# A hybrid decoder layer on eight cores: another order of the projection groups, attention heads beside weight-only steps, gate arithmetic in columns

## The diff under test

The order of the main groups becomes fox values, RG input, the two mLSTM pairs, fox keys. Fox values use all eight PSUM banks at once, one chunk of weights against both halves of x. RG's weights are laid out so that one channel tile's weights are in two chunks, which are freed as soon as that tile is done. The sum of squares of x comes from a second, token-major copy of x. The gate logits are computed with the high and low part of their weights side by side in one stationary operand, transposed at once, and all their later arithmetic is done in tiles with tokens on the partitions. Attention heads stand beside 44 steps that need only the own block (part of rg_gate, fox_gate, w_ple, w_out), and these chunks come through the main ring. Of w_gate, eight chunks are loaded behind w_out's last, and eight more behind those. The products of the layer are the same, but for one of the three parts of the gate logits' product.

```diff
-ALL_GROUPS = ("rg_x", "fox_v", "fox_k", "ml_a", "ml_b")
-OWN_GROUPS = ("fox_q", "fox_gate", "ml_q", "rg_gate", "ml_o", "ml_gate")
-TAIL = [("w_out", r, h) for r in range(8, 12) for h in range(2)] + [("w_gate", r, h) for r in range(4, 8) for h in range(2)]
-LATE = [("w_gate", r, h) for r in range(4) for h in range(2)]
-OWN_STEPS = [("in", g, k) for g in range(len(OWN_GROUPS)) for k in range(KD)]
-OWN_STEPS += [("ple", h, k) for h in range(2) for k in range(KP)]
-OWN_STEPS += [("w_out", r, h) for r in range(8) for h in range(2)]
-BESIDE = {1: (0, 8, 15, 3, 0), 2: (8, 16, 9, 3, 3), 3: (24, 24, 1, 2, 3), 4: (ACT_HI, OWN_TAIL - ACT_HI, 14, 3, 0)}
+ALL_GROUPS = ("fox_v", "rg_x", "ml_a", "ml_b", "fox_k")
+OWN_GROUPS = ("ml_q", "fox_q", "ml_o", "ml_gate", "rg_gate", "fox_gate")
+TAIL = [("in", 4, k) for k in range(4, KD)] + [("in", 5, k) for k in range(KD)] + [("ple", h, k) for h in range(2) for k in range(KP)]
+TAIL += [("w_out", r, 1) for r in (8, 9)] + [("w_out", r, 0) for r in (8, 9)]
+TAIL += [("w_out", r, h) for r in (10, 11, 0, 1, 2, 3, 4, 5) for h in range(2)]
+TAIL += [("w_out", r, h) for h in range(2) for r in (6, 7)]
+N_TAIL = len(TAIL)
+TAIL += [("w_gate", r, h) for r in (2, 6, 3, 7) for h in range(2)]
+LATE = [("w_gate", r, h) for r in (0, 4, 1, 5) for h in range(2)]
+OWN_STEPS = [("in", g, k) for g in range(4) for k in range(KD)] + [("in", 4, k) for k in range(4)]
+BESIDE = [("own", O_RG + j) for j in range(4)] + [("tail", n) for n in range(N_TAIL)]
+SCORES_AT = (7, 10, 13, 16, 19, 22, 25, 28)
...
             for k in range(KD):
-                pe.wait_ge(s_xh, k + 1)
-                pe.wait_ge(s_mh, k + 1)
-                for u in range(RG_T):
-                    wc = slice(u * P, (u + 1) * P)
-                    mm(RG_BANK[u][:, :], main_h[k][:, wc], xh[:, k, half(0)], start=(k == 0), stop=False)
...
+                for h in range(2):
+                    blocks = range(4 * h, 4 * h + 4)
+                    pe.wait_ge(s_xh, 2 * k + h + 1)
+                    pe.wait_ge(s_mh, k + 1)
+                    for b in blocks:
+                        mm(V_BANK[b], xh[:, k, b * P:(b + 1) * P], main_h[k][:, :], start=(k == 0), stop=False)
+                    pe.wait_ge(s_xl, 2 * k + h + 1)
+                    pe.wait_ge(s_msp, k + 1)
+                    for b in blocks:
+                        mm(V_BANK[b], xl[:, k, b * P:(b + 1) * P], main_h[k][:, :], start=False, stop=False)
+                        last = mm(V_BANK[b], xh[:, k, b * P:(b + 1) * P], main_l[k][:, :], start=False, stop=(k == KD - 1))
...
+            def rg_step(u, k):
+                c, h = divmod(u, 2)
+                n = KD + 2 * c + k // 4
...
+            def gate_rows():
+                pe.wait_ge(s_wg, 3)
+                pe.wait_ge(s_rr, 2)
+                pe.wait_ge(s_vs, 6)
+                for h, bank in enumerate((pC, pV)):
+                    for k in range(KD):
+                        mm(bank[0:96, :], wg[:, k, :], xh[:, k, half(h)], start=(k == 0), stop=False)
+                        last = mm(bank[0:96, :], wg[:, k, :], xl[:, k, half(h)], start=False, stop=(k == KD - 1))
+                    last.then_inc(s_g, 1)
-            pe.wait_ge(s_wg, 2)
-            for h, bank in enumerate((pO, pT)):
-                pe.wait_ge(s_zx, 3 + h)
-                for k in range(KD):
-                    last = step(bank[0:GATES, :], wg_h[:, k, :], wg_l[:, k, :], xh[:, k, half(h)], xl[:, k, half(h)],
-                                k == 0, k == KD - 1)
-                last.then_inc(s_g, 1)
...
+            phase(1, None, {
+                3: [lambda: rstd_rows()],
+                16: [lambda: gate_rows()],
+                18: [lambda: rg_gates(0, 0)],
+                20: [lambda: rg_gates(0, 1)],
+                22: [lambda: gate_columns()],
+                35: [lambda: gate_sums()],
+                43: [lambda: gate_maxima()],
+                50: [lambda: rg_gates(1, 0)],
+                54: [lambda: rg_gates(1, 1)],
+                58: [lambda: gate_spread()],
             })
...
+            extra = {KD * (b + 1) + 7: [lambda b=b: k_transposes(b)] for b in range(NB - 1)}
+            extra[3] = [lambda: state(1, OWN - 1)]
+            extra[7] = [lambda: inter(1, (s_ins, 2))]
+            phase(4, range(NB), extra)
+
+            extra = {6: [lambda: ml_y_transposes()], 5: [lambda: k_transposes(NB - 1)], 20: [lambda: rg_gate_transposes()],
+                     29: [lambda: fox_y_transposes(0)], 38: [lambda: fox_y_transposes(1)]}
+            for h, i in enumerate(SCORES_AT):
+                extra.setdefault(i, []).append(lambda h=h: scores(h))
+                extra.setdefault(i + 3, []).append(lambda h=h: probs_transposes(h, 0))
+                extra.setdefault(i + 3, []).append(lambda h=h: probs_transposes(h, 1))
+                extra.setdefault((*SCORES_AT, i + 4)[h + 1] + 1, []).append(lambda h=h: fox_head(h))
+            for i in range(N_BESIDE):
+                for job in extra.get(i, ()):
+                    job()
+                beside(i)
+            for i in range(N_BESIDE, N_BESIDE + 4):
+                beside(i)
```

More of the change, by code:

```diff
@@ L102, in main_freed @@
     if n >= N_MAIN:
-        return "tail", n - N_MAIN + 1
-    return ("unit", KD * (g + 1)) if k == KD - 1 else ("step", (KD - 1) * g + k + 1)
+        i = n - N_MAIN
+        return ("last", TAIL_LAST[i]) if i in TAIL_LAST else ("tail", i + 1 - sum(1 for j in TAIL_LAST if j < i))
+    if g == 0:
+        return ("unit", KD) if k == KD - 1 else ("step", k + 1)
+    if g == 1:
+        return ("unit", KD + k + 1) if k % 2 else ("step", KD - 1 + k // 2 + 1)
+    return ("unit", KD * (g + 1)) if k == KD - 1 else ("step", KD - 1 + RG_T + (KD - 1) * (g - 2) + k + 1)
 def own_freed(j):
@@ L126, in load_order @@
         for i in range(NB * KD):
[L127 to L134, removed]
+            unit, k = divmod(i, KD)
+            if g == 1 and unit % 2 and k in (3, 7):
+                order.append(("main", KD + unit - 1 + k // 4 + RING))
+            if g > 1 and unit == NB - 1:
+                order.append(("main", KD * g + k + RING))
+            if i in OWN_AT[g]:
+                order.append(("own", OWN_AT[g][i] + OWN_RING))
+    for i, (kind, n) in enumerate(BESIDE):
+        if (kind, n) == ("tail", N_TAIL - RING):
+            order += [("late", n) for n in range(len(LATE))]
+        order.append(("main", N_MAIN + n + RING) if kind == "tail" else ("own", n + OWN_RING))
+    order += [("main", N_MAIN + n + RING) for n in range(N_TAIL, len(TAIL))]
     return [(kind, n) for kind, n in order if n < {"main": N_MAIN + len(TAIL), "own": len(OWN_STEPS), "late": len(LATE)}[kind]]
@@ L343, in load @@
                         count, value = main_freed(n - RING)
-                        sp.wait_ge({"unit": s_mu, "step": s_ms, "tail": s_ts}[count], value)
+                        sp.wait_ge({"unit": s_mu, "step": s_ms, "last": s_tu, "tail": s_ts}[count], value)
                     sp.dma_start(main_raw[n % RING][:, :], source((kind, n))).then_inc(l_main[n % RING], 16)
@@ new lines, in beside @@
+                last.then_inc(s_tu if n in TAIL_LAST else s_ts, 1)
+            def rg_step(u, k):
+                c, h = divmod(u, 2)
+                n = KD + 2 * c + k // 4
+                if h == 0 and k % 4 == 0:
+                    pe.wait_ge(s_msp, n + 1)
+                if k == 0:
+                    pe.wait_ge(*((s_vs, u + 1) if u < 2 else (s_zx, u - 1)))
+                hi, lo = slot(("main", n))
+                wc = slice(k % 4 * P, (k % 4 + 1) * P)
+                last = step(pA[h][:, :], hi[:, wc], lo[:, wc], xh[:, k, half(h)], xl[:, k, half(h)], k == 0, k == KD - 1)
+                if k == KD - 1:
+                    last.then_inc(s_mu, 1)
+                elif h and k == 3:
+                    last.then_inc(s_ms, 1)
@@ L480, in main @@
             def main(g, unit, k, b):
-                n, u = KD * g + k, NB * g + unit
+                n = KD * g + k
                 if unit == 0:
@@ new lines, in rg_gate_transposes, with fox_y_transposes @@
+            def rg_gate_transposes():
+                pe.wait_ge(s_og, 3)
+                pe.wait_ge(s_ple, 1)
+                for i in range(4):
+                    last = tp(pO[:, i * P:(i + 1) * P], mg_t[:, i * P:(i + 1) * P], ident)
+                last.then_inc(s_rgt, 1)
+            def fox_y_transposes(r):
+                pe.wait_ge(s_fo, 3 * r + 3)
+                if r:
+                    pe.wait_ge(s_yl, 3)
+                for i in (2 * r, 2 * r + 1):
+                    last = tp(pV[:, i * P:(i + 1) * P], fox_o[:, i * P:(i + 1) * P], ident)
@@ L716, in _ @@
             }
             for b in range(OWN - 1):
-                extra.setdefault((b + 2, 6), []).append(lambda b=b: state(1, b))
-            phase(4, before, extra)
-            def tail(i):
-                pe.wait_ge(s_msp, N_MAIN + i + 1)
-                return slot(("main", N_MAIN + i))
-            def tail_out(i):
```

(171 more changed lines are left out.)

1250 lines of the change are left out of this document (570 added, 680 removed).

## The computation

```python
D_MODEL, SEQ, PLE_DIM = 1024, 1024, 256       # BATCH = DEPTH = 1
RG_WIDTH = 512; FOX_HEADS, FOX_HEAD_DIM = 8, 64; ML_HEADS, ML_HEAD_DIM, ML_CHUNK = 4, 128, 128

def rglru(xr, conv_w, conv_b, wa, ba, wx, bx, lam):       # causal conv of 4 taps, then a recurrence
    xc = conv4(xr, conv_w) + conv_b
    r = sigmoid(blockdiag(xc, wa) + ba); i = sigmoid(blockdiag(xc, wx) + bx)
    log_a = -8.0 * r * softplus(-lam)
    a = exp(log_a); b = sqrt(-expm1(2 * log_a)) * (i * xc)
    return scan(h = a * h + b)

def forgetting_attention(q, k, v, f_logit, b_f, q_g, k_g):
    qh, kh = rmsnorm(heads(q), q_g), rmsnorm(heads(k), k_g)
    c = cumsum(log_sigmoid(f_logit + b_f))
    s = qh @ kh.T * scale + c[q] - c[k]       # causal mask
    return softmax(s) @ heads(v)

def mlstm(q, k, v, i_logit, f_logit, o_logit, b_i, b_f):  # chunkwise, stabilised: per chunk
    num = w_inter * (q @ C) + (q @ k.T * exp(D - m_t)) @ v
    den = w_inter * (q @ n) + sum(scores)
    h = num / max(abs(den), exp(-m_t))
    C = decay * C + (wk * k).T @ v            # and n likewise
    return sigmoid(o_logit) * h

def reference(x, p, ...):
    u = rmsnorm(x, norm_g)
    z = u @ w_in      # rg_x, rg_gate, fq, fk, fv, ff, f_gate, mq, mk, mv, mi, mf, mo, m_gate
    y_rg = rglru(rg_x, ...) * silu(rg_gate)
    y_fox = forgetting_attention(fq, fk, fv, ff, ...) * silu(f_gate)
    y_ml = mlstm(mq, mk, mv, mi, mf, mo, ...) * silu(m_gate)
    h = x + concatenate([y_rg, y_fox, y_ml]) @ w_out
    gate = sigmoid(rmsnorm(h, ple_norm_g) @ w_ple_gate)
    return h + gate * (p @ w_ple)
```

## Baseline

| | us |
|---|---|
| median of the times before (420.95 to 422.11) | 421.53 |
| profiled execution, its own time | 422.58 |
| its span on the slowest core | 420.8 |
| TensorE busy (91% of the span) | 383.9 |
| VectorE busy (55%) | 232.8 |
| ScalarE busy (45%) | 188.6 |
| GpSimd busy (36%) | 152.5 |

### Profiler output for the unedited kernel

One profiled execution on the slowest core, in us unless ns is written; L12 is line 12 of the kernel. 1 busy time (PEld: TensorE's weight loads), 2 busy tenths in 40 slices (PEclk: granted clock), 3 DMA queues, 4 the chain that ended last, 5 costly groups with the idle time before them and its releaser, 6 DMA issues.

```text
span 420.8 us, 4799 instructions; the slowest of 8 cores (410.8 to 420.8 us)
## 1 busy us (share of the span) xinstructions
PE 383.9 (91%) x1754; PEld 299.1 (71%) x1754; DVE 232.8 (55%) x369; ACT 188.6 (45%) x337; POOL 152.5 (36%) x137
## 2 busy tenths in 40 slices
PE   4996999997498999699998999999999999999895
PEld 3783867685176777487875788887887878887674
DVE  3999877879998767814275141221226426103374
ACT  5981428376258579232162241122226337224454
POOL 1776000929430005624645633735100241643100
PEclk9999999999599999899999999999999999999699
DMA  7993070013010342212383311213236622227331
GB/s 211 270 306 115 2 174 27 0 52 100 0 50 2 78 126 84 64 50 76 87 228 98 100 50 51 76 50 101 71 92 188 201 76 75 94 82 199 114 113 50
DMA packets 22726, 41.89 MB, mean 100 GB/s; under 512 B 2640, under 2 KB 2896, under 8 KB 22704
## 3 DMA queue, kind: packets, MB, share of 16 engines
q1 hardware_dynamic: 22144, 40.90, 33.8%
q10 hardware_dynamic: 560, 0.69, 0.5%
HBM read 41.06 MB, written 0.52 MB: 99 GB/s over the span
## 4 chain that ended last, share of the span: by engine, by line
PE 57%; DVE 24%; DMA 9%; ACT 8%; issue 2%; SPq 0%; DVEq 0%; ACTq 0%
PE pA L409 10%; PE pA L411 10%; PE pA L410 10%; DMA main_raw<-in_w_all 7%; DVE xl L1171 5%; DVE main_l L1164 3%; PE pV L593 3%; DVE zx L1252 2%; DMA own_raw<-in_w_out 2%; PE pT L582 2%; PE pO L411 2%; PE pO L409 2%; PE pO L410 2%; PE pS L563 2%; PE pS L573 1%
## 5 line engine op out<-in xcount | busy, mean ns | idle before, releaser
L400 POOL TENSOR_TENSOR own_l<-own_raw,own_h 128x512 fp32r<-128x512 f32 x68 | 91.8, 1354 | 74.3 <-ACT own_h L1083 70.4
L409 PE MATMUL pA<-main_h,xh 128*128 128x512 f32 x240 | 100.6, 419 | 0.4 <-DVE main_l L1164 0.4
L411 PE MATMUL pA<-main_h,xl 128*128 128x512 f32 x240 | 94.5, 394 | 0.0
L410 PE MATMUL pA<-main_l,xh 128*128 128x512 f32 x240 | 94.1, 392 | 0.0
L396 POOL CAST own_h<-own_raw 128x512 fp32r<-128x512 f32 x48 | 36.5, 761 | 117.1 <-DMA own_raw<-in_w_own 117.1
L409 PEld LDWEIGHTS pA<-main_h,xh 128*128 128x128 f32 x240 | 45.6, 190 | 10.2 <-issue 1.5
L1164 DVE TENSOR_TENSOR main_l<-main_raw,main_h 128x512 fp32r<-128x512 f32 x56 | 43.5, 813 | 16.4 <-ACT main_h L788 16.2
L411 PEld LDWEIGHTS pA<-main_h,xl 128*128 128x128 f32 x240 | 45.3, 189 | 10.0
L410 PEld LDWEIGHTS pA<-main_l,xh 128*128 128x128 f32 x240 | 45.6, 190 | 8.1 <-issue 0.7
L788 ACT ACTIVATE main_h<-main_raw 128x512 fp32r<-128x512 f32 x56 | 33.0, 624 | 24.0 <-DMA main_raw<-in_w_all 23.7
L1014 ACT ACTIVATE vt<-pA,stat 128x256 f32<-128x256 f32 x16 | 7.6, 473 | 53.0 <-PE pA L411 52.9
(11 more groups left out here) (312 smaller groups left out, 722.6 us busy)
## 6 DMA issues: line engine op xcount, KB each, us to landing
own_raw<-in_w_own SPq DMA_DIRECT2D x48, 256.0 KB, 2.6
main_raw<-in_w_all SPq DMA_DIRECT2D x40, 256.0 KB, 5.3
xraw<-in_xT SPq DMA_DIRECT2D x16, 256.0 KB, 10.0
own_raw<-in_w_out SPq DMA_DIRECT2D x16, 256.0 KB, 2.6
main_raw<-in_w_out SPq DMA_DIRECT2D x8, 256.0 KB, 5.1
late_raw<-in_w_gate SPq DMA_DIRECT2D x8, 256.0 KB, 6.7
main_raw<-in_w_gate SPq DMA_DIRECT2D x8, 256.0 KB, 5.2
own_raw<-in_w_ple SPq DMA_DIRECT2D x4, 256.0 KB, 3.1
```

What stands on the lines that cost most here:

```text
L400: g.tensor_tensor(own_l[i][:, :], own_raw[i][:, :], own_h[i][:, :], ALU.subtract).then_inc(s_osp, 1)
L409: mm(bank, st_h, mv_h, start=first, stop=False)
L410: mm(bank, st_h, mv_l, start=False, stop=False)
L411: return mm(bank, st_l, mv_h, start=False, stop=last)
```

## On the chip

The edit saved 3.9% of the run time.

The kernel after takes 403.79 us (median of 11, 403.01 to 405.98) against 420.52 us (median of 10) before on the same chip: a ratio of 0.9611, 95% interval 0.9584 to 0.9637, 16.7 us less. The profiled execution took 404.38 us, with a span of 402.4 us on its slowest core (395.2 to 402.4 us over the cores, mean granted clock 0.988 to 1.000). Some executions show a lower granted clock on one die; the times given are medians of all executions, the ratios and their intervals compare only those without it, and a run of which nearly all executions show it has no ratio.

What follows compares the result with a forecast made beforehand. TensorE was taken to bound the kernel, busy 383.9 of 420.8 us. Gains of 32 us against 5 us of new cost gave 421.5 - 32 + 5 = 394.5, stated as 394 us, 8 times in 10 between 386 and 407.

Steps and rivals of the forecast that it cites:

- The RG gate wait: RG phase: TensorE's 8.6 us wait for a VectorE convolution behind full-row gate arithmetic was to go whole.
- The clock around that wait: Around the RG gate wait: clock 0.57, so the 5.7 us busy there were said to hold about 2.5 us of loss.
- The key transposes: Fox keys: transposes waited 6.6 us; standing about 8 us later behind their products, some 6 us were to go.
- The wait for the low part of x: RG's second half: the 3.5 us wait was to go, since a values chunk carries 24 matmuls.
- The 16 matmuls taken from the gate logits: Gate logits: products shrink from three and a half to two per chunk; 16 matmuls of about 0.39 us gone, 6 us.
- three weight steps: Heads: three weight steps (3.5 us) and a value product (1.9 us) between scores and transposes were expected to cover the maximum and exponential.
- The end: From 385 to 421 us: TensorE idles 8.2 us at clock 0.77; with the mLSTM tail moved away, 5 us gained, clock included.
- New short waits: Where RG turns into mLSTM pairs and where heads begin: new waits costing 4 us.
- small column products: Gates: little column products on TensorE, a new cost of 1 us.

## Afterwards

### Why the prediction held its range and overstated the gain

**The main cause.** TensorE is the busiest engine, and it stopped waiting for VectorE. RG has four channel tiles, each with a set of gate products. TensorE's wait at the third set fell from 8.6 to 0.2 us and its wait at the transposes of the fox keys from 6.6 to 0.2 us. That is 14.8 of the 18.4 us by which the profiled spans differ, and the low clock behind the waits, worth 2.1 and 1.8 us, went with them. Before, full-row arithmetic for the gates stood in VectorE's queue ahead of the RG convolution, and RG's last scan ahead of the norm of the second block of keys (4.0 of the 6.6 us; 2.0 more stood behind ScalarE). With 15.1 us of idle work put back into VectorE's queue in the RG phase, a wait of 13.4 us came up, now at the RG projection, and the kernel after took 424.3 us, a ratio of 1.0025 to the kernel before. With TensorE's products moved to a later place in the kernel before, and VectorE's work left as it was, the wait turned up at the eviction of fox values, 11.4 us on core 3, and the kernel was 1.1% slower. So in the RG phase the load of VectorE's queue is the cause, and the place of TensorE's work is not. For the keys that is read from the trace: putting the transposes at their old places brought no wait back, and no run put the scan back. How much of the relief comes from less arithmetic, how much from order and how much from quieter neighbours was not taken apart.

**Forecast and outcome.** 394 us was forecast (386 to 407) and 403.8 us measured, 10 us above the forecast and within its range. The forecast had 32 us of gain against 5 us of new cost; 16.7 us came. Step by step:

- The RG gate wait, 8.6 us, was taken whole, and 8.4 us went. It was called the wait of the first gate products, and it was that of the third set; the reason given, row arithmetic in VectorE's queue ahead of the convolution, is what the runs bear out.
- The clock around that wait was priced at 2.5 us, from 5.7 us of work at 0.57. The products behind it, with the matmul after them, held TensorE for 5.7 us there (111.27 to 117.00 us) and those of the second set for 3.7 us at full clock (75.94 to 79.60), so it cost 2.1 us. After, that phase is at 1.00. This term stands, slightly too high.
- The key transposes were forecast to lose 6 us of wait, since they would stand further behind their products. The wait did fall by 6.4 us, but that reason is wrong, and the size came out by luck: in the kernel before the transposes stood between one step earlier and three steps later than now, and with those places put back the kernel after took 411.6 us, against 412.3 us unchanged on the same chip, and waited 0.5 us on core 0. In the trace 4.0 us of the wait stood behind the RG scan in VectorE's queue, and 2.0 us behind a rounding of weights on ScalarE that waited for its load. The low clock behind the first of these waits was left out of the forecast: its transposes and the next seven matmuls took 4.3 us from 176.05 us on, and some 2.5 us at full clock, so another 1.8 us went with it.
- The wait for the low part of x, 3.5 us, was forecast to go and went. The reason given was a step that carries more matmuls. The trace has a second reason that was not foreseen: the operation itself fell from a median of 1.77 to 0.75 us, once GpSimd's additions beside it were gone. No run tells the two apart. The page GPSIMD Engine Reference (Specifications) of the Trainium skill says that GpSimd shares its SBUF interfaces with VectorE, and contends with instructions of it that read two SBUF inputs; this one does, and the trace agrees.
- The 16 matmuls taken from the gate logits were priced at 0.39 us each, 6 us. They hold TensorE for 0.23 us each: put back as idle ones they took 3.7 us. The mistake was to take a row's mean duration, in which neighbouring matmuls overlap, for the distance between two starts. The page Perfetto Trace Analysis (Tensor Engine Instruction) of the Trainium skill says that the end of a matmul in a profile is estimated and not observed; the starts, 0.23 us apart, bear out that durations don't add up here. The same mistake made three weight steps, nine matmuls, look like 3.5 us instead of some 2.1 us, so the heads were less amply covered than was thought: their transposes wait 1.2 us once.
- The end is the step that failed outright. From 385 us on 5 us were to be won, since the mLSTM tail had moved away. In the trace the waits in the same last 36 us went from 3.3 us (1.5 and 1.1 of them for the mLSTM state) to 5.5 us (2.6 for y, 1.7 for h, 1.2 for its transpose), and the clock falls to 0.66 there as before. All the idle time of TensorE in these 36 us went from 8.2 to 10.2 us, for 113 and 111 matmuls. The mLSTM waits did go, and others took their place. Before, eight chunks of w_gate were loaded at 322 us and rounded at 352 us, and only the other eight were loaded from 386 us on; after, all 16 are loaded from 370 us on and rounded in the last 27 us. With three orders on ScalarE and VectorE changed, so that y, h and the first part of its transpose came ahead of some of these chunks, the kernel took 413.0 us, against 412.3 us unchanged; four roundings of w_gate, which wait for their loads, and a table load of 1.3 us still stood ahead of the transposed h on ScalarE. Which of the loads, the roundings and the chain from w_out over h to w_gate holds the end stays open; a run with w_gate loaded early was not made.
- New short waits were put at 4 us, and small column products at 1 us. In the trace the waits outside the start and the end that have no counterpart above sum to 5.1 us after (2.9 for mLSTM's keys) and 3.8 us before, 1.3 us more, so the 4 us were too high by 2.7 us. No run prices the column products.

The parts that the traces show are 8.4 + 2.1 + 6.4 + 1.8 + 3.5 + 3.6 = 25.8 us of gain, against 2.2 us more waits at the end, 1.3 us of other waits, and 2.8 us more at the start. The last is chance: TensorE's first wait is 6.3 to 9.9 us over the cores before and 6.1 to 9.2 us after, and the slowest core happened to have 6.3 and 9.1. That leaves 19.5 us, where the two profiled spans differ by 18.4 us; the other 1.1 us, the column products among them, was not taken apart. Against the 27 us forecast the end is the largest miss (5 us of gain forecast and 2.2 us of waits added, some 7 us), then the matmuls' price (2.4 us). Two errors the other way, 1.8 us of low clock left out and 2.7 us too much for new waits, helped the time to stay within the range.

### What to carry to other kernels

Where the busiest engine waits, read the queue of the engine that it waits for: work that stands there in order is what to shorten or to move. Moving the waiting instruction only moved the wait here. Price matmuls by the distance between two starts in the timeline, not by their mean duration. When work is moved away from the end, price what stays and what is put off to the end, here the loads and roundings of eight more chunks.

### What the runs showed of the hardware

The clock can differ between cores of one chip, and the gain with it. With the unchanged kernel after, on another chip than that of the result, the spans and mean granted clocks of three cores were:

```profile
core 3: 396.9 us, clock 0.991
...
core 6: 402.4 us, clock 0.963
core 7: 409.5 us, clock 0.962
```

In the dense first phase, 10 to 60 us, core 3 issued 215 matmuls and core 7 189, at a mean granted clock of 0.86 on core 7 (0.81 from 20 to 55 us):

```profile
10.00:60.00 50.00, 50.00 (x189) 41.34 (x188) 27.53 (x49) 29.13 (x53) 10.60 (x10) 0.86 0.81 259
```

There the change gained 11.7 us (424.0 to 412.3), and 16.7 us on the first chip, where no core of the profiled run fell below 0.988. On cores 0 to 3 alone the mean span fell by 16.9 us on this chip too (415.5 to 398.6). The page TensorE: Matmul & The Clock Gate (Seeing it yourself) of the Trainium skill tells of a limiter that takes a whole die to 13/16 of the full clock under dense matmuls of several of its cores. By it all cores of the die should slow alike. Core 7's 0.81 has that size, but cores 4 and 5 of the same die had a mean of 0.99 from 10 to 60 us where cores 6 and 7 had 0.86, so the trace bears it out in part only.

VectorE's operations on few partitions were no cheaper than wide ones: in the kernel before two additions on 4x1024 elements took 1.52 and 2.17 us beside work of GpSimd, where the idle maxima on 128x1024 took 15.08 / 12 = 1.26 us an operation.
